# Half of a paged value sum moved from TensorE to GpSimd, in a one-core decoder layer

**Profile.** The page is one execution under the profiler, slowest core; times in us unless marked ns, Lnnn a source line. Parts: engine busy times, 40 slices in busy tenths (PEclk is TensorE's granted clock), DMA queues, the critical chain, the costliest instruction groups (busy, mean ns, idle before and its releaser), DMA issues.

```text
span 1512.0 us, 21242 instructions
## 1 busy us (share of the span) xinstructions
PE 1404.9 (93%) x7890; PEld 759.7 (50%) x7890; DVE 943.1 (62%) x1829; ACT 337.4 (22%) x713; POOL 497.9 (33%) x503
## 2 busy tenths in 40 slices
PE   5999989999989989999999999888999988999997
PEld 4444446777767868778645543222333322333333
DVE  4599994333242387437778837666776666686637
ACT  4111133332353323441123111110111110111120
POOL 2132100221000013100011256574676674677510
PEclk9999999999999999999999999998999998999999
DMA  9788736787513488738611699999999999999987
GB/s 337 269 302 308 281 126 233 273 303 287 205 50 126 155 265 264 257 116 287 212 56 56 252 368 418 416 418 418 397 414 417 391 419 418 397 353 397 390 343 285
DMA packets 139337, 441.52 MB, mean 292 GB/s; under 512 B 31624, under 2 KB 59660, under 8 KB 104176
## 3 DMA queue, kind: packets, MB, share of 16 engines
q0 software_dynamic: 65088, 303.29, 51.3%
q1 hardware_dynamic: 68674, 125.56, 23.9%
q10 hardware_dynamic: 5504, 11.71, 2.0%
HBM read 511.72 MB, written 45.65 MB: 369 GB/s over the span
## 4 chain that ended last, share of the span: by engine, by line
PE 44%; DMA 26%; DVE 16%; issue 6%; POOL 4%; ACT 2%; SPq 1%; POOLq 0%; ACTq 0%; DVEq 0%
DMA arena<-h_rows,arena 14%; PE bank L2161 13%; DMA arena<-in_w_exp_up_dram,arena 8%; DVE arena L1441 5%; DVE arena L1443 5%; PE bank L2376 4%; PE bank L2388 4%; POOL arena L786 3%; PE bank L2543 3%; PE bank L2084 2%; PE bank L2197 2%; DVE arena L1945 2%; DMA arena<-expert_rows 1%; PE bank L2613 1%; PE bank L2414 1%
## 5 line engine op out<-in xcount | busy, mean ns | idle before, releaser
L1945 DVE STREAM_TRANSPOSE arena<-arena 32x256 f32<-32x256 f32 x736 | 322.3, 438 | 115.8 <-DMA arena<-h_rows,arena 105.5
L2543 PE MATMUL bank<-arena 128*64 128x512 f32 x1536 | 352.7, 611 | 41.4 <-DMA arena<-in_w_exp_up_dram,arena 40.4
L2161 PE MATMUL bank<-arena 128*128 128x260 f32 x1024 | 236.7, 387 | 0.0
L2543 PEld LDWEIGHTS bank<-arena 128*64 128x64 f32 x1536 | 110.2, 138 | 248.6 <-issue 243.0
L2161 PEld LDWEIGHTS bank<-arena 128*128 128x128 f32 x1024 | 192.6, 192 | 30.7 <-issue 0.4
L2084 PE MATMUL bank<-arena 128*128 128x512 f32 (+1 forms) x448 | 190.2, 582 | 4.4 <-ACT arena L933 4.4
L2568 PE MATMUL bank<-arena 128*64 128x512 f32 x768 | 173.1, 592 | 1.2 <-DVE arena L1971 0.6
L2084 PEld LDWEIGHTS bank<-arena 128*128 128x128 f32 x448 | 84.5, 190 | 104.4 <-issue 97.0
L786 POOL DMA_INDIRECT arena<-in_w_exp_gate_dram,arena x96 | 97.1, 1012 | 115.3 <-issue 59.5
L2568 PEld LDWEIGHTS bank<-arena 128*64 128x64 f32 x768 | 55.7, 136 | 110.2 <-issue 107.9
L786 POOL DMA_INDIRECT arena<-in_w_exp_down_dram,arena x96 | 95.3, 993 | 34.0 <-issue 28.7
(11 more groups left out here) (469 smaller groups left out, 1630.4 us busy)
## 6 DMA issues: line engine op xcount, KB each, us to landing
arena<-in_w_ada_dram SPq DMA_DIRECT2D x24, 1024.0 KB, 7.6
arena<-in_w_merge_gate_dram SPq DMA_DIRECT2D x16, 1024.0 KB, 6.6
arena<-expert_rows SPq DMA_DIRECT2D x16, 1024.0 KB, 12.3
arena<-in_w_in_dram SPq DMA_DIRECT2D x6, 2048.0 KB, 14.2
gate_logits<-arena ACTq DMA_DIRECT2D x32, 260.0 KB, 5.2
arena<-gate_logits SPq DMA_DIRECT2D x8, 1040.0 KB, 6.5
arena<-in_cache_swa_k_dram SPq DMA_DIRECT2D x24, 192.0 KB, 6.1
arena<-in_cache_swa_v_dram SPq DMA_DIRECT2D x24, 192.0 KB, 4.1
```

Of the source, the lines that this page charges most:

```text
L1945: ins = dve.transpose(xT[q][32 * n:32 * n + 32, :, 32 * r:32 * r + 32], src)
L2161: last = mm(o[:, 0:HALF], gate_place(q)[:, c, ms], hT[:, c, row_half[u % 2]], start=(c == 0), stop=(c == KC - 1))
L2543: ins = mm(bank[gu_bank[q]][r, :].rearrange("p (g n) -> p g n", g=2), xT[q][:, c, r], wgu[2 * q + lane][:, :, c, :], start=(c == 0), stop= ...
```

**Timings so far.**

| | us |
|---|---|
| median of 3 runs (1511.12 to 1520.96) | 1513.2 |
| profiled execution | 1513.71 |
| its span | 1512.0 |
| TensorE busy in the span | 1404.9 |
| VectorE busy | 943.1 |
| ScalarE busy | 337.4 |
| GpSimd busy | 497.9 |

**Task.**

```
past_k = sb_k[layer][page_table].reshape(bsz, -1, B_HEADS, B_HEAD_DIM)
past_v = sb_v[layer][page_table].reshape(bsz, -1, B_HEADS, B_HEAD_DIM)
z = jnp.einsum('bqhd,bkhd->bhqk', q, k_all) * dh ** -0.5 + bias[None, :, None, None]
log_after = lax.cumsum(log_keep, axis=z.ndim - 1, reverse=True) - log_keep
a = jnp.where(mask, jnp.exp(log_beta + log_after), 0.0)
return jnp.einsum('bhqk,bkhd->bqhd', a, v_all.astype(F32))
```

**Patch.** Samples 0 to 3 (16 gathers) are summed by TensorE as before, with two buffers instead of four and two chunks to three items. Samples 4 to 7 (16 gathers) go into three buffers of their own, one of which is the place of the first gate panel. GpSimd multiplies each chunk by its weights, adds the four chunks of a sample, then adds its eight rows down to one, in which each partition still has its own sum; a matmul with ones at the end of mixer B sums over partitions. GpSimd issues both kinds of gather between its operations. Two semaphores are merged with others, the loads of the first windows of mixer A of the samples wait for the end of GpSimd's sums and stand behind the gate panels 8 to 10, and a buffer of mixer B of the prompt is split.

```diff
+SUM_SLOTS = [s[c] for s in ((0, 1, 4, 1), (4, 0, 1, 0), (1, 4, 0, 4), (0, 1, 4, 1)) for c in range(4)]
...
-        vbuf = [ring + 4096, ring + 6144, W + 3072, W + 5120]
+        vbuf = [ring + 4096, ring + 6144, W + 3072, W + 5120, MOD + 1024]
...
+            def product_values(n):
+                if n == 0:
...
+                if n >= 2:
+                    pool.wait_ge(sem["kvv_used"], n - 1)
+                page_rows(A["cache_sb_v"], view(vbuf[2 + n % 2], [2048]), n // 4, n % 4, 2 + n % 2)
+            def sum_values(v):
...
+                if v == 2:
+                    pool.wait_ge(sem["fl_ps"], gate_used(0))
+                page_rows(A["cache_sb_v"], view(vbuf[slot], [2048]), NS // 2 + v // 4, v % 4, slot)
+            def weighted(v):
...
+                w = bs_w[:, NS // 2 + s, 8 * c:8 * c + 8, :].unsqueeze(3).to_broadcast([P, 8, BH, HD])
+                step(pool.tensor_tensor(chunk, chunk, w, ALU.mult))
+            def joined(v):
...
+                step(pool.tensor_tensor(first, first, chunk, ALU.add))
+            def rows_summed(s):
+                first = view(vbuf[SUM_SLOTS[4 * s]], [8, BW])
+                step(pool.tensor_tensor(first[:, 0:4, :], first[:, 0:4, :], first[:, 4:8, :], ALU.add))
+                step(pool.tensor_tensor(first[:, 0:2, :], first[:, 0:2, :], first[:, 2:4, :], ALU.add))
+                step(pool.tensor_tensor(bs_acc[s], first[:, 0, :], first[:, 1, :], ALU.add))
+            sum_values(0)
+            sum_values(1)
+            product_values(0)
+            product_values(1)
+            pool.wait_ge(sem["bs_act"], 2)
+            asked = 2
+            for v in range(16):
+                weighted(v)
+                if asked < min(16, 2 + 13 * (v + 1) // 10):
+                    product_values(asked)
+                    asked += 1
+                if v == 0:
+                    sum_values(2)
+                if v % 4:
+                    joined(v)
+                if v % 4 == 3:
+                    rows_summed(v // 4)
+                ahead = ((), (v + 2,), (v + 2,), (v + 2, v + 3))[v % 4]
+                for n in ahead:
+                    if n < 16:
+                        sum_values(n)
+                if asked < min(16, 2 + 13 * (v + 1) // 10):
+                    product_values(asked)
+                    asked += 1
+            pool.sem_inc(sem["bs_acc"], 1)
...
-                for n in range(4 * i // 3, 4 * (i + 1) // 3):
+                for n in range(2 * i // 3, 2 * (i + 1) // 3):
                     bs_values(n)
...
-            pe.wait_ge(sem["bs_ov"], NS // 2)
+            pe.wait_ge(sem["bs_acc"], 1)
             for b in range(NS):
                 for hp in range(2):
+                    values, pick = (bs_ov[:, b, :], sel4) if b < NS // 2 else (bs_acc[b - NS // 2], ones[:, 0:BH])
```

More of the change, by code:

```diff
@@ L57 @@
 b_z b_l b_lk b_after b_sum b_e b_a b_pv b_o
-    kvk_used kvv_used qb_ps as_used       as_ov as_pv as_o
-idx_ready        bs_ov q_all
+    kvk_used kvv_used qb_ps gather4       as_ov as_pv as_o
+bs_acc        bs_ov q_all
  c_x c_e c_q c_k c_lev c_cp  c_kt c_ktc c_pv c_s c_raw c_sum c_sqrt hg_out
@@ L98 @@
 IN_ORDER = [2, 0, 1, 3, 4, 5, 6]
-KEYS_GATHERED = [11, 11, 10, 0]
-ALL_GATHERED = [n + 8 for n in KEYS_GATHERED]
+ALL_GATHERED = [11 + 5, 11 + 6, 10 + 8]
 def dense_plan():
@@ L138, in a_item @@
     return 2 * (i // (2 * NT)) + i % 2, i % (2 * NT) // 2
+SUM_SLOTS = [s[c] for s in ((0, 1, 4, 1), (4, 0, 1, 0), (1, 4, 0, 4), (0, 1, 4, 1)) for c in range(4)]
+VALUES_GATHERED = [11, 11, 10, 0, 0]
 def gate_used(q):
@@ L282, in trunk @@
         blb = [view(W + 3840 * i + 2560, [JW]) for i in range(2)]
-        b_suf = [view(at, [640]) for at in (AM, MOD + 2 * D)]
+        b_suf = [(view(AM, [384]), view(AM + 384, [256])), (view(AM + 640, [384]), orow[:, 0, 896:1152])]
         JPIECE = [(0, 0, 512, 0), (1, 512, 384, 0), (2, 896, 384, 0)]
@@ L307, in trunk @@
         bs_ov = mod_sb[:, 0:2, :].rearrange("p a (b n) -> p (a b) n", n=BW)
-        BS_BANK = [2, 3, 2, 3]
+        BS_BANK = [2, 3]
+        bs_acc = [orow[:, b, 640:640 + BW] for b in range(NS // 2)]
         ck, cb = (view(W + 1024 * i, [2, SEQ]) for i in range(2))
@@ L464, in late_load @@
                 if n == 0:
-                    sp.wait_ge(sem["kvv_used"], 32 + NS)
+                    sp.wait_ge(sem["kvv_used"], 16 + NS)
                 if n >= 3:
@@ L522, in window_load @@
                 if n < 4:
-                    sp.wait_ge(sem["kvv_used"], 32)
+                    sp.wait_ge(sem["bs_acc"], 1)
                 elif n < 12:
@@ L532, in window_load @@
                         load(win_places[3 * (n - 12) + g], src[SWA - P * step:SWA:step, :], "win_v")
[L534 to L538, removed]
+            for q in range(2, 11):
                 gate_load(q)
@@ L543, in _ @@
                     load(as_q.rearrange("p b n -> p (b n)"), sqd.rearrange("b n -> (b n)").partition_broadcast(P), "q_all")
+            for n in range(4):
+                window_load(n)
+            for q in range(11, 13):
+                gate_load(q)
             sp.wait_ge(sem["bs_pe"], 2)
@@ L731, in late_param, with page_rows @@
                         param(w_router, A["w_router"][0].rearrange("(c p) n -> p c n", p=P))
-            pool.wait_ge(sem["idx_ready"], 1)
-            for n in range(64):
-                cache = A["cache_sb_k"] if n < 32 else A["cache_sb_v"]
+            pool.wait_ge(sem["p_ready"], 3)
+            def page_rows(cache, dst, b, c, slot):
                 src = cache[0].rearrange("n (q r) h d -> (n q) (r h d)", q=16)
-                b, c = (n % 32) // 4, n % 4
+                pool.indirect_dma_start(out=dst, out_offset=None, in_=src,
+                                        in_offset=bass.IndirectOffsetOnAxis(ap=idx_kv[:, b, c:c + 1], axis=0)).then_inc(sem[f"gather{slot}"], 16)
+            for n in range(32):
                 if n < 3:
                     pool.wait_ge(sem["h_ps"], 2 * TILES)
-                elif n < 32:
+                else:
                     pool.wait_ge(sem["kvk_used"], n - 2)
[L744 to L748, removed]
+                page_rows(A["cache_sb_k"], key_slot[n % 3].rearrange("p r n -> p (r n)"), n // 4, n % 4, n % 3)
+                if 6 <= n < 14:
+                    late_param(n - 6)
+            def product_values(n):
+                if n == 0:
                     pool.wait_ge(sem["t_ps"], 17)
@@ L751, in _ @@
                     pool.wait_ge(sem["rows_out"], 16 * 8)
[L752 to L758, removed]
@@ L759, in _ @@
-                if 6 <= n < 14:
-                    late_param(n - 6)
+                if n >= 2:
[3 more added lines that the diff above has]
+                if v == 0:
+                    pool.wait_ge(sem["dense_out"], LATE_OUT - TILES)
+                    pool.wait_ge(sem["kvk_used"], 32)
+                slot = SUM_SLOTS[v]
+                if v == 2:
+                    pool.wait_ge(sem["fl_ps"], gate_used(0))
+                page_rows(A["cache_sb_v"], view(vbuf[slot], [2048]), NS // 2 + v // 4, v % 4, slot)
@@ new lines, in weighted @@
+            def weighted(v):
+                s, c, slot = v // 4, v % 4, SUM_SLOTS[v]
+                pool.wait_ge(sem[f"gather{slot}"], 16 * (VALUES_GATHERED[slot] + SUM_SLOTS[:v].count(slot) + 1))
+                chunk = view(vbuf[slot], [8, BH, HD])
+                w = bs_w[:, NS // 2 + s, 8 * c:8 * c + 8, :].unsqueeze(3).to_broadcast([P, 8, BH, HD])
+                step(pool.tensor_tensor(chunk, chunk, w, ALU.mult))
+            def joined(v):
+                first, chunk = view(vbuf[SUM_SLOTS[v // 4 * 4]], [2048]), view(vbuf[SUM_SLOTS[v]], [2048])
+                step(pool.tensor_tensor(first, first, chunk, ALU.add))
@@ L1048, in _ @@
             act.wait_ge(sem["a_o"], NI)
-            act.wait_ge(sem["kvv_used"], 32)
+            act.wait_ge(sem["kvv_used"], 16)
             def b_logits(h):
@@ L1088, in _ @@
                 evict(f)
-            act.wait_ge(sem["s_soft"], 1)
+            act.wait_ge(sem["s_soft"], 2)
             fn(as_p, bank[4][0:48, 0:392], ACT.Exp, bias=nm[0:48, 0:1], scale=SCALE).then_inc(sem["s_act"], 1)
@@ L1427, in _ @@
                 step(ts_(idx_kv[:, :, c], pt_sb, float(c), None, ALU.add))
-            dve.sem_inc(sem["idx_ready"], 1)
+            dve.sem_inc(sem["p_ready"], 1)
             d8 = ident[0:NS, 0:NS]
@@ L1536, in _ @@
                     a_out(i - 1)
-                if i in (6, 12, 18):
-                    bs_values(i // 6 - 1)
+                if i == 14:
+                    bs_values(0)
             a_out(NI - 1)
-            bs_values(3)
+            bs_values(1)
             def b_front(h):
@@ L1550, in b_front @@
                 step(last)
[L1551 to L1554, removed]
+                after0, after1 = b_suf[s]
+                dve.tensor_copy(after0[:, 0:P], bz[s][:, JO[1]:JO[1] + P])
+                dve.tensor_copy(after1[:, 0:P], bz[s][:, JO[2]:JO[2] + P])
```

(23 more changed lines are left out.)

**Predicted.** TensorE was taken as mixer A's limit, its 15 us saving outweighed by waits for gathers issued late by GpSimd: mixer A ends 13 us later and the rest shifts by that, giving 1526 us, 8 times in 10 between 1506 and 1543.

**Effect.** New time over old: 1.0236, so slower.

| | before | after |
|---|---|---|
| median, us | 1514.84 | 1552.03 |
| lowest to highest, us | 1511.12 to 1520.96 | 1545.43 to 1555.08 |
| profiled execution, us | 1513.71 | 1545.43 |
| its span, us | 1512.0 | 1543.4 |

The kernel is slower: ratio 1.0236, 95% interval 1.0205 to 1.0267. The forecast was 1526 us, with 1543 as the upper end of its range.

The account below looks back on a forecast made before the run.

Parts of the forecast that it names:

- TensorE is the limit in mixer A, and 15 us come off it.: Mixer A: TensorE busy 50.00 of 50.00 us; moving 16 of 32 products off it saves 16 x 0.92 = 15 us.
- GpSimd stands still until the fourth gate fill is done, about 278 us.: Start of mixer A: GpSimd waits for the fourth gate fill until about 278 us, before its sums proceed.
- A 128x2048 operation takes 5.3 us, since VectorE is a third busy.: GpSimd in mixer A: each 128x2048 operation put at 4.7 to 6.8 us, taken as 5.3.
- Products are issued 10.5 us apart, so TensorE waits for gathers, and mixer A ends 13 us later.: Mixer A: gathers every 10.5 us against 8.2 wanted; TensorE waits from about item six, ending near 418 instead of 404.88.
- GpSimd finishes its sums before mixer B ends, so there is no wait there, and what follows shifts by the 13 us.: Mixer B: GpSimd's sums end near 475 us, cause no wait, and everything after mixer A shifts by 13 us.
- The way to the other side: Mixer A: GpSimd operations of 4.3 us or less, gathers keep up, most of 15 us gained, 1500 us; over 1% faster 0.10.

**Why the prediction was wrong.**

The main cause: while GpSimd multiplies or adds, reading SBUF, VectorE's operations that read two inputs from SBUF, and its copies, have to wait (they are held). The forecast had priced GpSimd's work by its own time and by the gathers behind it, and never by what it does to VectorE. Mixer B's front, from its first scores on TensorE to TensorE's second part of head 0, ends with a chain of such VectorE operations; it took 39.1 us instead of 14.8, 24.3 of the 32.0 us that the changed kernel had lost by the end of mixer B. Ten useless additions on GpSimd in the old kernel, with nothing else changed in its work, made it 22.6 us slower and its front 35.4 us long. With GpSimd's last sums held back from the front in the changed kernel the front took 14.9 us, and the kernel 1540.9 instead of 1552.0, since those sums then lengthened the later heads by 12 us.

**"TensorE is the limit in mixer A, and 15 us come off it."** Right. With GpSimd's arithmetic left out, and one gather moved, mixer A took 136.9 us against 150.5, the kernel 1506.4 us beside 1515.5, and TensorE was busy 132.50 us in mixer A instead of 147.65. In the changed kernel, where it kept waiting, it was busy 138.28 us, at a granted clock of 0.93 instead of 0.99; the forecast had no term for that.

**"GpSimd stands still until the fourth gate fill is done, about 278 us."** Right: 12.4 us of standing still, up to 279.65 us. Moving that gather behind a product gather shortened mixer A by 4.4 us.

**"A 128x2048 operation takes 5.3 us, since VectorE is a third busy."** Too long: 3.63 us for the multiplication, 4.53 for the addition. I took the spread of 2.34 to 3.43 us in another stage for what VectorE costs GpSimd, and did not ask what GpSimd then costs VectorE.

**"Products are issued 10.5 us apart, so TensorE waits for gathers, and mixer A ends 13 us later."** Near in size, by a partly different way. It ended 8.3 us later, having begun 2.3 us earlier. With the softmax operation's input moved to PSUM, which freed it of every hold, mixer A took 154.3 us instead of 161.1: 6.8 us went with the holds. The rest, up from 136.9 us without the arithmetic, went with late gathers and the GpSimd arithmetic before them: TensorE still waited 27.6 us for gathers, and not at all without the arithmetic.

**"GpSimd finishes its sums before mixer B ends, so there is no wait there, and what follows shifts by the 13 us."** This is the step that failed. GpSimd was indeed done, at 455 us, long before the sums are wanted at 547. But an engine off the path can hold one that is on it with no semaphore between them. Of the 32.0 us lost up to that point the front alone is 24.3, by the waits of VectorE behind GpSimd; what the forecast had counted, at 13, came to the other 7.7.

**The way to the other side, 1500 us,** asked for GpSimd operations of 4.3 us or less and gathers that keep up. The multiplications were that short (3.63 us) and the additions nearly (4.53), but the gathers did not keep up: with the held softmax operation freed, the one gather moved and the last sums held back, mixer A still took 153.2 us against 150.5, and TensorE waited 21.2 us for gathers in it. The holds were not in the condition at all.

**What to carry to other kernels.**

Before work is moved to GpSimd, list the VectorE operations that run beside it and read two inputs from SBUF, or copy within it: each can wait for the GpSimd operation in progress, so a chain of 0.29 us operations beside 4.5 us ones runs at GpSimd's pace. What that costs depends on whose path it is: 38 us of holds were worth 6.8 us in mixer A, and 24.3 us of holds 24.3 in mixer B's front. Keep GpSimd's reads of SBUF out of stretches where such a chain sets the end, or put one input of the VectorE operation in PSUM. And an engine that both computes and issues gathers delays each gather by the operation before it; with two buffers there was no slack for that.

**What the runs showed of the hardware that was not expected.**

A VectorE operation with one input in PSUM and one in SBUF was not held at all (693 ns at most, beside 3.6 and 4.5 us GpSimd operations), and GpSimd writes of 128x2048 held only copies. With each 128x2048 operation of GpSimd cut in four of 128x512, queued back to back, a 0.29 us VectorE operation took 3.99 us once, as beside one long operation; elsewhere in the same run VectorE came in between queued pieces, and none of the four short operations that follow each other in mixer B's front took over 1.36 us. With a wait behind each piece, a pause of 0.08 us, no softmax operation took over 2.22 us. GpSimd is held in turn: one addition of 4.53 us took 5.64. And TensorE's granted clock averaged 0.65 of full speed in the front of the changed kernel, where it was busy 9.64 of 39.1 us, against 0.93 in the front before.
